# Input and output weights by converting transfers inside the Fourier stage, and the gate applied to the result

### Which function is being tuned?

```python
h = rms_norm(x, norm_w) * (1.0 + scale) + shift          # shift, scale, gate from c @ ada_w, per sample
p = split_proj(h @ w_in)                                 # w_in: 1024 x 3104
a = gla_mixer(p); c = swa_mixer(p); d = na_mixer(p)      # three attention-like mixers
b = fourier_mix(p['b_v'])                                # fft2 over tokens and 64 channels, real part, @ w_f
y = concat([a * silu(a_g), b * silu(b_g), c * silu(c_g), d * silu(d_g)]) @ w_out   # w_out: 1024 x 1024
x = x + gate[:, None, :] * y                             # gate: one value per output column
```

### Which lines change?

- `p.W` is kept from one layer to the next: Fourier and output tiles are laid out behind it (`ar.reset(base)`). To make room in the Fourier stage, `f.RT` is laid over `X0p`, `f.G` over `X1`, `f.Y` over `M3`. The two halves of the output weights, `o.W`, take what is left of `X1` and `M3`, and the other output tiles stay below them.
- The weights stage runs for layer 0 only, with its barrier. For layer 1, `pool_fnet` of layer 0 starts eight transfers from float32 `wp` straight into bf16 `p.W` (GpSimd's queue converts on the way). TensorE waits for them at the first products of the projection.
- `pool_fnet` of either layer then waits for the second round of Fourier products (which read `X1` and `M3`) and starts eight converting transfers of `wo` into `o.W`. For the same reason SP now waits for that round before it loads the gates `f.G`.
- The output stage loads no weights and scales none. TensorE uses the same unscaled `o.W` for all tiles. VectorE multiplies each half of the product by the gate row (PSUM to `o.xo`), waits for that, and adds the residual in place; the PSUM bank is given back after the multiplication (`o.gx`).

```diff
-        s.w_ld = [sig("w_ld%d" % i, 4, 16) for i in range(2)]
-        s.w_act, s.w_pool = sig("w_act", 8), sig("w_pool", 8)
+        s.w_ld = [sig("w_ld%d" % i, [4, 0], 16) for i in range(2)]
+        s.w_pre = sig("w_pre", [0, 8], 16)
+        s.w_act, s.w_pool = sig("w_act", [8, 0]), sig("w_pool", [8, 0])
...
     def lay(self):
...
-        ar.reset()
+        ar.reset(base)
...
+        x0p = ar.off
         f.X0p = ar.get([64, 128, 128], BF16)
...
+        f.RT = ar.at([128, 2, NT], BF16, x0p)
+        x1 = ar.off
+        f.X1 = ar.get([128, 128, 128], BF16)
+        f.G = ar.at([128, NTILE, 256], BF16, x1)
+        m3 = ar.off
+        f.M3 = ar.get([128, 64, 2, 128], BF16)
+        f.Y = ar.at([128, NTILE, 256], BF16, m3)
...
+        o.W = [ar.at([128, 4, D], BF16, x + NTILE * 512) for x in (x1, m3)]
+        ar.reset(base)
         o.gcol, o.GB = ar.get([128, 8, 2, 128], F32), ar.get([128, 2, D], F32)
-        o.W, o.wst = ar.ring([128, 8, D], BF16, 2), ar.ring([128, D], F32, 2)
...
     def sp(self, e):
...
-            self.sp_weights(e, l)
+            if l == 0:
+                self.sp_weights(e, l)
...
     def pe_proj(self, e, l):
...
+                if l > 0 and i == 0:
+                    e.wait_ge(s.w_pre.sem, s.w_pre.at(l, 8))
...
     def sp_fnet(self, e, l):
...
+        e.wait_ge(s.mm.sem, s.mm.at(l, 32 + self.nb2[l]))
         for a in range(0, TOUT[l], 4):
             b = min(a + 4, TOUT[l])
             e.dma_start(out=f.G[:, a:b, :], in_=self.Gs[a * 128:b * 128, 256:512].rearrange(
...
     def pool_fnet(self, e, l):
...
         e.tensor_copy(out=f.fwb, in_=f.fwf).then_inc(s.fw.sem, 1)
+        if l + 1 < DEPTH:
+            for k in range(8):
+                e.dma_start(out=self.p.W[:, k, :], in_=self.L[l + 1]['wp'][k * 128:(k + 1) * 128, :]).then_inc(
+                    self.s.w_pre.sem, 16)
+        e.wait_ge(s.mm.sem, s.mm.at(l, 32 + self.nb2[l]))
+        for k in range(8):
+            e.dma_start(out=self.o.W[k // 4][:, k % 4, :], in_=self.L[l]['wo'][k * 128:(k + 1) * 128, :]).then_inc(
+                self.s.o.ld_w.sem, 16)
         self.stage_end(e)
...
     def sp_outp(self, e, l):
...
-        for k in range(8):
-            if k >= 2:
-                e.wait_ge(s.wd.sem, s.wd.at(l, k - 1))
-                if not last:
-                    e.wait_ge(s.wp.sem, s.wp.at(l, k - 1))
-            e.dma_start(out=o.wst[k % 2], in_=self.L[l]['wo'][k * 128:(k + 1) * 128, :]).then_inc(s.ld_w[k % 2].sem, 16)
...
     def pe_outp(self, e, l):
...
             if k == 1:
-                e.wait_ge(s.wd.sem, s.wd.at(l, 8))
...
+                e.wait_ge(s.ld_w.sem, s.ld_w.at(l, 8))
...
                     if b >= 6:
-                        e.wait_ge(s.add.sem, s.add.at(l, b - 5))
+                        e.wait_ge(s.gx.sem, s.gx.at(l, b - 5))
...
-                                      rhs=o.W[wi][:, q, h * 512:(h + 1) * 512], start=(q == 0), stop=(q == 7))
+                                      rhs=o.W[q // 4][:, q % 4, h * 512:(h + 1) * 512], start=(q == 0), stop=(q == 7))
...
     def dve_outp(self, e, l):
...
-        for k in range(8):
-            e.wait_ge(s.ld_w[k % 2].sem, s.ld_w[k % 2].at(l, k // 2 + 1))
-            e.tensor_tensor(out=o.W[0][:, k, :], in0=o.wst[k % 2], in1=o.GB[:, 0, :], op=ALU.mult).then_inc(s.wd.sem, 1)
+        e.wait_ge(s.gb.sem, s.gb.at(l, 2 if last else 4))
...
-                e.tensor_tensor(out=o.xo[n % 3][:, h * 512:(h + 1) * 512], in0=ps[banks[b % 6]],
-                                in1=o.xt[n % 3][:, h * 512:(h + 1) * 512], op=ALU.add).then_inc(s.add.sem, 1)
+                c = slice(h * 512, (h + 1) * 512)
+                e.tensor_tensor(out=o.xo[n % 3][:, c], in0=ps[banks[b % 6]], in1=o.GB[:, 1 if not last and n < 2 else 0, c],
+                                op=ALU.mult).then_inc(s.gx.sem, 1)
+                e.wait_ge(s.gx.sem, s.gx.at(l, b + 1))
+                e.tensor_tensor(out=o.xo[n % 3][:, c], in0=o.xo[n % 3][:, c], in1=o.xt[n % 3][:, c],
+                                op=ALU.add).then_inc(s.add.sem, 1)
...
     def pool_outp(self, e, l):
...
-                e.tensor_tensor(out=o.W[1][:, k, :], in0=o.wst[k % 2], in1=o.GB[:, 1, :], op=ALU.mult).then_inc(s.wp.sem, 1)
```

More of the change, by code:

```diff
@@ L319, in sems @@
         o.gcm, o.gb_mm, o.gb = sig("o_gcm", [2, 1]), sig("o_gb_mm", [4, 2]), sig("o_gb", [4, 2])
-        o.ld_w = [sig("o_ld_w%d" % i, 4, 16) for i in range(2)]
-        o.wd, o.wp = sig("o_wd", 8), sig("o_wp", [8, 0])
+        o.ld_w = sig("o_ld_w", 8, 16)
         nt = [34, NH // 128]
@@ L326, in sems @@
         o.tp, o.yt = sig("o_tp", nt), sig("o_yt", nt)
-        o.mm, o.add = sig("o_mm", [2 * k for k in nt]), sig("o_add", [2 * k for k in nt])
+        o.mm, o.gx = sig("o_mm", [2 * k for k in nt]), sig("o_gx", [2 * k for k in nt])
+        o.add = sig("o_add", [2 * k for k in nt])
     def stage_end(self, e):
@@ L389, in lay @@
         a.fin, a.fst = ar.ring([128, 3, 256], F32, 3), ar.ring([128, 12], F32, 3)
-        ar.reset()
+        ar.reset(base)
         f = self.f = NS()
         f.X0 = ar.get([64, 64, 256], BF16)
-        f.X3 = ar.at([128, 64, 2, 128], BF16, ar.base)
+        f.X3 = ar.at([128, 64, 2, 128], BF16, base)
+        x0p = ar.off
         f.X0p = ar.get([64, 128, 128], BF16)
-        f.X1, f.M3 = ar.get([128, 128, 128], BF16), ar.get([128, 64, 2, 128], BF16)
-        f.D1, f.CH, f.RT = ar.get([64, 128], BF16), ar.get([128, 8, 128], BF16), ar.get([128, 2, NT], BF16)
-        f.G, f.Y = ar.get([128, NTILE, 256], BF16), ar.get([128, NTILE, 256], BF16)
+        f.RT = ar.at([128, 2, NT], BF16, x0p)
[5 more added lines that the diff above has]
+        f.Y = ar.at([128, NTILE, 256], BF16, m3)
+        f.D1, f.CH = ar.get([64, 128], BF16), ar.get([128, 8, 128], BF16)
         f.fwf, f.fwb = ar.get([128, 2, 256], F32), ar.get([128, 2, 256], BF16)
@@ L400, in lay @@
         f.CHc, f.X3c = ar.get([128, 2, 128], BF16), ar.get([128, 2, 512], BF16)
-        ar.reset()
         o = self.o = NS()
+        o.W = [ar.at([128, 4, D], BF16, x + NTILE * 512) for x in (x1, m3)]
+        ar.reset(base)
         o.gcol, o.GB = ar.get([128, 8, 2, 128], F32), ar.get([128, 2, D], F32)
-        o.W, o.wst = ar.ring([128, 8, D], BF16, 2), ar.ring([128, D], F32, 2)
         o.yt, o.xt = ar.ring([128, D], BF16, 3), ar.ring([128, D], F32, 3)
         o.yT, o.xo = ar.ring([128, 8, 128], BF16, 3), ar.ring([128, D], F32, 3)
+        assert ar.off <= x1
     def sp(self, e):
@@ L421, in pe @@
         for l in range(DEPTH):
-            self.stage_end(e)
+            if l == 0:
+                self.stage_end(e)
             self.pe_proj(e, l)
@@ L430, in act @@
         for l in range(DEPTH):
-            self.act_weights(e, l)
+            if l == 0:
+                self.act_weights(e, l)
             self.act_proj(e, l)
@@ L439, in dve @@
         for l in range(DEPTH):
-            self.dve_weights(e, l)
+            if l == 0:
+                self.dve_weights(e, l)
             self.dve_proj(e, l)
@@ L447, in pool @@
         for l in range(DEPTH):
-            self.pool_weights(e, l)
+            if l == 0:
+                self.pool_weights(e, l)
             self.pool_proj(e, l)
@@ L1842, in pe_outp @@
             if k == 1:
-                e.wait_ge(s.wd.sem, s.wd.at(l, 8))
-                if not last:
-                    e.wait_ge(s.wp.sem, s.wp.at(l, 8))
-                e.wait_ge(s.gb.sem, s.gb.at(l, 2 * nmod))
+                e.wait_ge(s.ld_w.sem, s.ld_w.at(l, 8))
             if k >= 1:
                 i = k - 1
-                wi = 0 if t0 + i >= 2 else 1
                 e.wait_ge(s.yt.sem, s.yt.at(l, i + 1))
@@ L1899, in pool_outp @@
         last = l == DEPTH - 1
-        if not last:
-            e.wait_ge(s.gb.sem, s.gb.at(l, 4))
-            for k in range(8):
-                e.wait_ge(s.ld_w[k % 2].sem, s.ld_w[k % 2].at(l, k // 2 + 1))
-                e.tensor_tensor(out=o.W[1][:, k, :], in0=o.wst[k % 2], in1=o.GB[:, 1, :], op=ALU.mult).then_inc(s.wp.sem, 1)
         t0 = 2 if last else 0
```

1 line of the change is left out of this document (removed).

### What does the profiler show before the change?

How to read it: one execution, slowest core, us unless ns; L and a number is a source line. 1 busy time by engine, 2 the same in 40 slices (tenths; PEclk the granted TensorE clock), 3 DMA queues, 4 the chain that set the end, 5 groups by cost and what they waited for, 6 DMA issues and landing times.

```text
span 2279.4 us, 44425 instructions; the slowest of 8 cores (2228.0 to 2279.4 us)
## 1 busy us (share of the span) xinstructions
PE 1589.0 (70%) x12244; PEld 886.3 (39%) x12244; DVE 1239.5 (54%) x3251; ACT 1245.0 (55%) x2625; POOL 846.9 (37%) x1144
## 2 busy tenths in 40 slices
PE   5299998996168877763837880899967277763747
PEld 1154444443134444442623340455445134432623
DVE  0156675766246767785852220467775245675732
ACT  1476676764467877674712112777756456664511
POOL 0124443445334546775031112044452223576101
PEclk9599999998578997775669995899989567775579
DMA  8523443433734444314237887233333823214167
GB/s 283 159 70 87 112 124 86 114 90 81 202 97 134 115 124 123 106 52 127 60 105 257 267 258 261 78 99 99 108 112 120 224 63 94 74 42 120 48 209 250
DMA packets 181122, 298.32 MB, mean 131 GB/s; under 512 B 27330, under 2 KB 133316, under 8 KB 175444
## 3 DMA queue, kind: packets, MB, share of 16 engines
q1 hardware_dynamic: 160324, 222.68, 33.4%
q0 software_dynamic: 20560, 72.79, 10.6%
HBM read 209.54 MB, written 85.89 MB: 130 GB/s over the span
## 4 chain that ended last, share of the span: by engine, by line
PE 43%; DMA 19%; DVE 11%; issue 10%; ACT 9%; SPq 4%; POOL 2%; DVEq 1%; POOLq 0%; ACTq 0%
PE psb L611 16%; PE psb L1856 5%; DMA work<-Ymix 5%; DMA work<-xin 4%; DMA work<-wp 4%; PE psb L1269 3%; PE psb L1339 3%; ACT work L1376 3%; PE psb L1251 2%; DMA work<-X 2%; DVE work L1460 2%; PE psb L593 2%; ACT work L666 2%; PE psb L1670 1%; DMA work<-Bv 1%
## 5 line engine op out<-in xcount | busy, mean ns | idle before, releaser
L611 PE MATMUL psb<-work 128*128 128x512 bf16 (+2 forms) x2752 | 603.6, 379 | 24.9 <-ACT work L676 24.9
L611 PEld LDWEIGHTS psb<-work 128*128 128x128 bf16 x2752 | 272.6, 99 | 333.3 <-issue 48.7
L1376 ACT ACTIVATE work<-psb 128x1024 bf16<-128x1024 f32 (+2 forms) x334 | 291.9, 901 | 49.6 <-PE psb L1251 48.1
L1251 PE MATMUL psb<-work 64*128 64x256 bf16 (+1 forms) x1324 | 132.7, 303 | 150.9 <-DMA work<-Gs 73.2
L1856 PE MATMUL psb<-work 128*128 128x512 bf16 x800 | 183.6, 384 | 0.0
L882 POOL TENSOR_TENSOR work<-work 128x384 f32<-128x384 f32 x54 | 59.5, 1102 | 328.5 <-DVE work L805 328.5
L1578 POOL TENSOR_TENSOR work<-work 128x128 bf16<-128x128 f32 x120 | 56.6, 472 | 322.1 <-ACT work L1403 322.1
L1872 ACT ACTIVATE work<-psb 128x1024 bf16<-128x1024 bf16 x50 | 51.2, 1023 | 228.9 <-PE psb L1839 228.9
L666 ACT ACTIVATE work<-psb,keep 128x128 bf16<-128x128 f32 x488 | 174.6, 445 | 2.0 <-PE psb L593 2.0
L593 PE MATMUL psb<-keep,work 128*128 128x128 f32 x544 | 79.7, 293 | 135.4 <-ACT work L658 112.0
L1893 DVE TENSOR_TENSOR work<-psb,work 128x512 f32<-128x512 f32 x100 | 69.2, 692 | 176.8 <-PE psb L1856 176.8
(11 more groups left out here) (170 smaller groups left out, 3413.8 us busy)
## 6 DMA issues: line engine op xcount, KB each, us to landing
work<-xin SPq DMA_DIRECT2D x68, 512.0 KB, 5.5
work<-X SPq DMA_DIRECT2D x50, 512.0 KB, 4.6
work<-wp SPq DMA_DIRECT2D x16, 1552.0 KB, 8.9
work<-ada_w SPq DMA_DIRECT2D x24, 1024.0 KB, 8.0
X<-work POOLq DMA_DIRECT2D x34, 512.0 KB, 6.9
work<-Aqkv SPq DMA_DIRECT2D x53, 256.0 KB, 4.7
work<-Ymix SPq DMA_DIRECT2D x50, 256.0 KB, 4.5
Gs<-work POOLq DMA_DIRECT2D x12, 1024.0 KB, 6.2
```

The source lines that it names most:

```text
L611: mm = e.matmul(ps[2 + m % 4][:, 0:hi - lo], lhsT=p.hT[i % 3][:, q, :], rhs=p.W[:, q, lo:hi], start=(q == 0), stop=(q == 7))
L1251: mm = e.matmul(bank[:, h, col:col + (hi - lo) * 128], lhsT=T[pslot(kt // 2)][j, 2 + hg, kt % 2 * 128:kt % 2 * 128 + 128], rhs=T[pslot(it. ...
L1376: e.activation(out=v.PT[b % NPT][:, :, 0:w], in_=self.ps4[:, i:i + 2, 0:w], func=AF.Exp).then_inc(t.ex.sem, 1)
```

### How fast was the old version?

| | |
|---|---|
| median of three runs | 2336.65 us (2297.07 to 2341.62) |
| the profiled execution, its time | 2280.96 us |
| its span on the slowest core (core 1) | 2279.4 us |
| TensorE busy, VectorE, ScalarE, GpSimd | 1589.0, 1239.5, 1245.0, 846.9 us |
| moved by DMA | 298.32 MB, 131 GB/s over the span |

### What did the forecast say?

No single limit: weights stage bound by bytes, Fourier stage with transfers idle, output loop a chain of waits. Savings of 43.8, 28.2 and 20.1 less 5.1, 5.0 and 14 gave -68 us, 2213; put at 2240, range 2190 to 2320.

### Faster or slower?

The edit saved 3.7% of the run time.

The median over all six executions of the changed kernel is 2294.78 us (2192.13 to 2324.5), of the kernel before beside it 2296.45 us; in most of the changed kernel's executions one die ran at a lower clock, and the comparison leaves these out. Its ratio is **0.9626, 95% interval 0.956 to 0.9693**: faster by 3.7%. Its profile is the one shown; its slowest core is core 6, that of the earlier trace rows was core 1.

A forecast was written before the change was run, and what follows sets the result against it.

The forecast's parts named there:

- Weights stage: Between layer 0's output stage and layer 1's projection: removing this stage saves 43.8 us, the projection's start unchanged.
- Start of layer 0: Output stage of layer 0: tile loads issue where the first `wo` load was, 28.2 us earlier, if `wo` has landed.
- late gates: Fourier stages: gates land when everything has, at 289 GB/s, delaying VectorE's multiplication 5.1 us in layer 0, 5.0 in layer 1.
- Start of layer 1: Output stage of layer 1: tile loads issue 20.1 us earlier; gates 5.0 us late in the Fourier stage before it.
- The output loop: Output stages: the second half's extra addition adds 0.88 us once in two tiles; 22 us at most, two thirds taken, 14.
- my condition for a price of 0: Output loop: the added instruction costs 0 if transfers set the pace, as a slower round empties a full queue.
- The 0.4 us more a tile that I named as a sign: Output stage: output rounds 0.4 us a tile longer would show the prediction right.
- The sum: Whole kernel: -43.8 - 28.2 - 20.1 + 5.1 + 5.0 + 14 = -68 us, from 2280.96 to 2213; chance 0.55.
- The level: Whole kernel: next runs' level unknown, profiled execution or the 56 us higher median; time put half way, at 2240.
- Slow converting transfers: Fourier stages: a low conversion rate delays VectorE's multiplication; 2301 us at 142 GB/s, no gain at 160; chance 0.25.
- GpSimd held up by VectorE: Layer 0's Fourier stage: transfers can't start while VectorE empties PSUM, everything 34 us later, 2247 us; chance 0.08.
- Every tile paying: Output loop: all 50 tiles pay 0.88 us for the gate multiplication, 44 instead of 14, 2243 us; chance 0.12.

The follow-up runs named there:

- a0: The changed kernel, run again unaltered with the experiments, against the kernel before: ratio 0.9619, 2196.8 us against 2280.25.

### Why was the prediction right or wrong, point by point?

**Direction and cause** were right: three idle stretches were removed, each gave about what was read from it, and undoing each half gave its part back.

**Weights stage.** Forecast 43.8, measured 43.2 us, and 43.5 come back when it is undone. The step that the projection's start does not change holds within 3 us, and the run with `wo` put back, in which this stage alone is gone, takes 664.8 us for projection and mixers, no longer than the 667.6 before.

**Start of layer 0.** The 28.2 us were right, and the 5.1 us of late gates beside them were not there: 29.4 measured. That the gates come in last was right, on all eight cores, and the run that asks for everything at once shows what it can cost: VectorE waits 31 to 34 us. What was mis-sized is the rate. I took 289 GB/s of a stage in which ScalarE and GpSimd convert; on core 6 of a0 the transfers reach 308, so 19.14 MB take 62.2 us where I had 66.2, and the products leave just that. That they leave enough is partly luck: on two of the cores the last gate landed 0.16 us before the multiplication. By the fit of the Trainium skill (DMA: Bandwidth & Descriptors, section Anatomy of one DMA) my estimate beside this was 46 us. The outcome (next to nothing late) is the one that it gives, but the measured 62.2 us lie far nearer to the rows' rate, and the start is on time by a hair rather than by 15 us.

**Start of layer 1.** The gates are late here: VectorE waits 4.74 us on core 6 where it waited 0.74, so 4.0 against a forecast of 5.0 (in the median over the cores it waits 3.4, so 2.6). Yet the start gained all 20.1 us, as 3.2 came from a step that I had left out: from the first load to the first store it took 15.2 us (2190.89 to 2206.1) and now takes 12.0 (2099.56 to 2111.5); the medians are 15.2 and 12.5. Two windows of the kernel before show where, columns as in the earlier trace rows:
```profile
2175.00:2195.00 20.00, 0.00 (x0) 0.00 (x0) 8.85 (x8) 0.30 (x1) 0.00 (x0) 0.50 0.59 187
2199.00:2204.00 5.00, 5.00 (x17) 1.98 (x16) 0.69 (x1) 1.02 (x1) 0.00 (x0) 0.59 0.19 78
```
While `wo` was loaded and scaled TensorE stood idle, and it multiplied the first tile at a granted clock of 0.59; after the change it comes straight from spreading the gates and multiplies at 1.00. The 16 products of a tile take 5.57 us there and 3.62 at 1.00, which is 2.0 of the 3.2 us. With `wo` put back the idle stretch, a clock of 0.61 and 15.1 us from load to store are back. So with the idle wait the low clock behind it went too.

**The output loop.** Forecast 14 within bounds of 0 and 22, measured 12.5 (11.8 by taking the gate out). The price on the chain was 0.80 us a round, where the estimate from two rows was 0.88; the new addition takes 693 ns, where the interpolation said 0.71 us. The rounds were miscounted: not every second tile is one, the chains pass the addition some 14 times in layer 0 and 6 or 7 in layer 1, where I had 17 and 8. So the full price was about 16 us and not 22, and less of it was paid back than the third that I took off: that 14 came out near 12.5 is two errors that offset each other. That some is paid back by the loads was right: those on the chain shorten from 4.78 to 4.42 us, and are back at 4.73 without the gate. That a fuller queue is what lengthens them is not shown. And the loop is limited by latency, not by the rate of transfers, which was my condition for a price of 0: it gains 36 us in layer 0 from deeper rings, while the transfers go up from 250 to 320 GB/s. The 0.4 us more a tile that I named as a sign were 0.2 in layer 0 and 0.4 in layer 1.

**The sum** of -68 should have been about -77 by these parts: 6.3 us more are the start of layer 0, 5.0 that of layer 1, 1.5 the loop, against 0.6 of the weights stage and 3.1 lost in projection and mixers. These 3.1 are no more than the runs differ by on a stretch that no experiment's edit touches (664.8 to 671.9 us). The time fell by 83.5; the other 6 us may be those of the slowest core, which lay 23 us above the median of the cores in the profile before and 14 in a0, and no run here takes them apart. **The level** was the larger error of the 2240: I went half way towards the median of three runs, which was 27 us. The later medians of the kernel before are 2280.25, 2285.41 and 2282.96, the level of the profiled execution, on which 2213 was worked out; measured was 2196.8. The range held by 7 us at its lower end, as a level that was too high and a gain that was too small both pointed the same way.

**The rivals.** *Slow converting transfers* fell: 297 to 318 GB/s over the cores, nearly twice the 160 at which it would have decided. Its mechanism, that the gates are late when much is in flight beside them, is real, as the run with all transfers at once shows. *GpSimd held up by VectorE* fell for the casts that empty PSUM: on core 6 the eight issues took 595 ns at most while VectorE was busy with them for 2.77 of the 4.40 us from 1077.5. But it did happen for something else. On five of the eight cores `fw` was converted before VectorE's copy of `X0` was over, and the first issue met that copy. Core 0 of a0 in the timeline:
```profile
1044.82 10.96 DVE L1789 COPY work<-work 64x4096 bf16<-64x4096 bf16 x1
...
1052.29 3.62 POOL L1813 DMA_DIRECT2D work<-wp  x1
...
1055.90 0.57 POOL L1813 DMA_DIRECT2D work<-wp  x1
```
The issue ends 0.1 us after the copy's end at 1055.78. On the other three, core 6 among them, it was the conversion itself that ended 0.5 us behind that copy: it took 2.93 to 4.00 us where it takes 0.6 on the five. The Trainium skill (SBUF — State Buffer, section Who interferes with whom) states that VectorE in a two-port mode, which copies can enter, and GpSimd block each other on the port pair that they share: whoever issues first has it for the whole instruction. That the copy was in such a mode no run here shows; the trace agrees in that GpSimd's operation ends right behind it, after 3.62 us, and that the issues beside the casts that empty PSUM take 0.60 us at most. The cost was some 3 us, of which next to nothing was waited for. *Every tile paying* fell with the run without the gate: 11.8 us and not 40.

### What carries over to other kernels?

Weights that a stage loads and converts while its multiplier idles are best asked for one stage earlier, by converting transfers; check the stretch by the bytes read, over about 300 GB/s as here, and ask what small transfer beside them is waited for. When a loop's rounds are load, product, addition, load, and the transfers have room, as here, its cost is latency: first give the loads more buffers or take the addition out of the load's wait, and work that looked expensive on the chain can become free, as the gate did here. Take a stage's start from its first store, not from its first load: in layer 1 here the idle stretch ahead also cost the first tile its clock.

### What did the runs show of the hardware?

- Eight cores at once each took in 19.14 MB, 16.9 of them by converting transfers and counted as float32, in 60.1 to 64.6 us (297 to 318 GB/s), 322 in the best window shown; plain bf16 of the same written size landed in about half the time.
- Beside 16.9 MB in GpSimd's queue, the last of 2.23 MB that SP began to ask for at the same time landed 60.8 us later, 1.6 us behind the last of the 16.9; already SP's nine issues took 54.02 us.
- One issue of GpSimd took 3.62 us instead of 0.57, or one small conversion 2.93 to 4.00 instead of 0.6, while VectorE copied within on-chip memory.
- After 20.7 us in which TensorE stood idle, the 16 products of a tile took 5.57 us at a mean granted clock of 0.59; at 1.00 they take 3.62 us.
- TensorE ran the output loop without a gap at 3.90 us a tile, at a granted clock of 1.00, beside transfers of 320 GB/s.
